# Attention logits from three products of parts, the early half of the out-projection in plain fp32, and another place for the turned values

**Profile.** How to read it: one execution, slowest core, us unless ns; L and a number is a source line. 1 busy time by engine, 2 the same in 40 slices (tenths; PEclk the granted TensorE clock), 3 DMA queues, 4 the chain that set the end, 5 groups by cost and what they waited for, 6 DMA issues and landing times. The chain is left out here.

```text
span 1207.5 us, 22046 instructions
## 1 busy us (share of the span) xinstructions
PE 1071.1 (89%) x7126; PEld 893.3 (74%) x7126; DVE 847.8 (70%) x1234; ACT 638.3 (53%) x1008; POOL 484.4 (40%) x303
## 2 busy tenths in 40 slices
PE   5899989999968978999999738999999999999994
PEld 4898988989967645766667526878777787888873
DVE  4797856564356556555554397888787989899887
ACT  5522111156532355544444226777776787878853
POOL 1121211122000225101121114878775786999960
PEclk9999989999987999999999959999999999999998
DMA  7216334332033720011111784678999878777343
GB/s 263 75 50 74 107 94 128 103 114 70 21 71 73 296 95 1 18 36 53 53 70 70 244 293 160 224 257 309 323 375 372 280 241 281 253 264 234 96 164 150
DMA packets 89478, 194.97 MB, mean 161 GB/s; under 512 B 9248, under 2 KB 32032, under 8 KB 88752
## 3 DMA queue, kind: packets, MB, share of 16 engines
q1 hardware_dynamic: 82784, 169.91, 41.0%
q0 software_dynamic: 6624, 24.12, 8.5%
HBM read 220.60 MB, written 31.51 MB: 209 GB/s over the span
## 5 line engine op out<-in xcount | busy, mean ns | idle before, releaser
L2277 PE MATMUL ps<-split 128*128 128x512 f32 x1728 | 416.6, 397 | 18.5 <-DVE split L2375 10.7
L2277 PEld LDWEIGHTS ps<-split 128*128 128x128 f32 x1728 | 320.6, 189 | 96.3 <-DVE split L2375 16.7
L2323 ACT CAST split<-weights 128x1024 fp32r (+1 forms) x288 | 298.3, 1052 | 103.9 <-PE ps L2277 86.8
L2375 DVE TENSOR_TENSOR split<-weights,split 128x1024 fp32r<-128x1024 f32 x216 | 302.3, 1452 | 48.5 <-ACT split L2323 47.8
L480 PE MATMUL ps<-xsplit,wsplit 128*128 128x384 f32 (+2 forms) x1440 | 242.3, 326 | 2.7 <-POOL wsplit L252 2.7
L2220 POOL TENSOR_TENSOR split<-weights,split 128x1024 fp32r<-128x1024 f32 x72 | 202.7, 2815 | 95.6 <-ACT split L2323 94.5
L480 PEld LDWEIGHTS ps<-xsplit,wsplit 128*128 128x128 f32 x1440 | 229.0, 191 | 3.9 <-POOL wsplit L252 3.1
L252 POOL TENSOR_TENSOR wsplit<-mem,wsplit 128x1024 fp32r<-128x1024 f32 x22 | 57.0, 2593 | 252.5 <-ACT wsplit L335 252.5
L1605 DVE TENSOR_REDUCE sml<-ps 128x1 f32<-128x1040 f32 (+7 forms) x64 | 46.5, 768 | 54.2 <-PE ps L1785 54.2
L1722 ACT COPY mem<-ps 128x512 f32<-128x512 f32 (+3 forms) x48 | 21.5, 481 | 113.4 <-PE ps L1804 75.4
L1548 POOL TENSOR_TENSOR sml<-sml 128x4 f32<-128x4 f32 x8 | 8.1, 1014 | 156.3 <-DVE sml L1626 156.3
(11 more groups left out here) (434 smaller groups left out, 1638.8 us busy)
## 6 DMA issues: line engine op xcount, KB each, us to landing
weights<-in_w_down SPq DMA_DIRECT2D x26, 2048.0 KB, 16.1
weights<-in_w_gate SPq DMA_DIRECT2D x50, 1024.0 KB
weights<-in_w_up SPq DMA_DIRECT2D x50, 1024.0 KB
mem<-in_w_in SPq DMA_DIRECT2D x22, 512.0 KB, 4.2
mem<-in_x SPq DMA_DIRECT2D x10, 512.0 KB, 3.7
mem<-in_w_out SPq DMA_DIRECT2D x1, 4096.0 KB, 14.9
h_d<-mem SPq DMA_DIRECT2D x8, 512.0 KB, 2.6
xn_d<-mem SPq DMA_DIRECT2D x8, 512.0 KB, 2.6
```

What stands on the lines that cost most here:

```text
L2277: mm = nc.tensor.matmul(ps[:, bank + h, :], x, w[place % RING][:, 512 * h:512 * h + 512], start=(k == 0 and p_ == 0), stop=(k == n - 1 and ...
L2323: nc.scalar.copy(WH[place % RING], raw(kind, k, q)).then_inc(wh_ready, 1)
L2375: nc.vector.tensor_tensor(WL[place % RING], raw(kind, k, q), WH[place % RING].bitcast(F32), ALU.subtract).then_inc(wl_dve, 1)
```

**Old kernel.**

| what | value |
|---|---|
| median of 3 runs | 1205.88 us (1202.41 to 5319.55) |
| the profiled execution | 1209.28 us, span 1207.5 us |
| mean granted TensorE clock | 0.961 of full speed |
| TensorE busy | 1071.1 us (89%) |
| VectorE / ScalarE / GpSimd busy | 847.8 (70%) / 638.3 (53%) / 484.4 us (40%) |
| plain fp32 logits (L1785), all 32 steps | 42.0 us busy in 224 records |
| recurrence (about 342 to 411 us), attention (about 419 to 680 us) | by the timeline |

**Task.**

```python
def diff_attention(zq, zk, zv, lq1, lk1, lq2, lk2, subln_g, lam_init, cos, sin):
    q = apply_rope(zq.reshape(bsz, length, 4, 2, 64), cos, sin)   # 4 heads, 2 components of 64
    k = apply_rope(zk.reshape(bsz, length, 4, 2, 64), cos, sin)
    ...
    for qs, qe in bounds:                                          # meta, then blocks of 128 queries
        s = jnp.einsum('bqhcd,bkhcd->bhcqk', q[:, qs:qe], k[:, :qe]) * scale
        p = jax.nn.softmax(jnp.where(causal, s, MASK_VALUE), axis=-1)
        a = p[:, :, 0] - lam * p[:, :, 1]
        outs.append(jnp.einsum('bhqk,bkhv->bqhv', a, v[:, :qe]))
...
    mixed = jnp.concatenate([y_ssm, y_rec, y_att], axis=-1)        # 256 + 256 + 512 wide
    h = h + mixed @ w_out
    h = h + hier_moe(rms_norm(h, norm_ffn_g), ...)
```

**Modification.** From the second query block on (step 4), logits are three fp32r products of split queries and keys instead of one plain fp32 product. The keys are split once (ScalarE casts, GpSimd subtracts, in steps 0 to 3), the queries block by block (ScalarE casts, VectorE subtracts). The early half of the out-projection goes back to plain fp32, so its four weight splits and the splits of the early part of `mixed` go away, and the other four weight splits move to steps 4 to 6. The first half of the turned values gets another buffer (the place of AK in place of AQ), so that its load waits for the first half of the last weight section only, and not for the end of the projection. The loads of AQ and AK change places.

```diff
-        VP = [view(oAQ, 2, 8 * 256), take(2, 8 * 256)]
+        VP = [view(oAK, 2, 8 * 256), take(2, 8 * 256)]
...
         def sp_hgrn(sp):
...
+            sp.wait_ge(half_used, NS - 1)
+            sp.wait_ge(y_stored, 32 * S5_T + 64)
+            sp_turned_v(sp, 0)
             sp.wait_ge(proj_done, NJ)
             sp.wait_ge(v_turned, NV)
-            sp.wait_ge(y_stored, 32 * S5_T + 64)
-            sp_turned_v(sp, 0)
             sp.wait_ge(u_done, 2)
             sp_turned_v(sp, 1)
...
             sp.wait_ge(o_done, 12)
+            sp.dma_start(AK, ak_d.rearrange("m p t -> p m t")).then_inc(akq_loaded, 16)
+            sp.wait_ge(sc_done, 16)
             sp.dma_start(AQ, aq_d.rearrange("m p t -> p m t")).then_inc(akq_loaded, 16)
-            sp.wait_ge(sc_done, 16)
-            sp.dma_start(AK, ak_d.rearrange("m p t -> p m t")).then_inc(akq_loaded, 16)
...
-        EARLY_SPLIT = True
+        EARLY_SPLIT = False
...
         def pool_attention(pool, link):
+            for h in range(4):
+                pool.wait_ge(whi_ready, key_split(h))
+                pool.wait_ge(qk_done, 2 * h + 2)
+                nc.gpsimd.tensor_tensor(KLO[:, h], AK[:, h], KHI[h].bitcast(F32), ALU.subtract).then_inc(wlo_ready, 1)
             for k in range(WSPLIT0, KD):
...
-                if n >= 4 and n % 4 == 0 and (n - 4) // 4 < NT:
-                    dve_early_mix(dve, (n - 4) // 4)
+                if n % 4 == 2 and n // 4 + 1 < NT:
+                    dve_query(dve, n // 4 + 1)
...
+                if n < 4:
+                    if n == 0:
+                        act.wait_ge(akq_loaded, 32)
+                    if n == 2:
+                        act.wait_ge(s5_done, 2)
+                    nc.scalar.copy(KHI[n], AK[:, n]).then_inc(whi_ready, 1)
+                if n % 4 == 1 and 1 <= n // 4 + 1 < NT:
+                    act_query(act, n // 4 + 1)
...
-        WO_AT = {1: (0,), 2: (1, 2), 3: (3, 4), 4: (5,), 5: (6, 7)}
+        WO_AT = {4: (4,), 5: (5,), 6: (6, 7)}
...
+        def act_query(act, p):
+            t = tile_of(p)
+            nc.scalar.copy(QHI[p % 2], AQ[:, :, P * t:P * t + P]).then_inc(xhi_ready, 1)
+
+        def dve_query(dve, p):
+            t = tile_of(p)
+            dve.wait_ge(xhi_ready, X_DONE + p)
+            nc.vector.tensor_tensor(MHIL[:, :, P * t:P * t + P], AQ[:, :, P * t:P * t + P], QHI[p % 2].bitcast(F32), ALU.subtract).then_inc(q_split, 1)
...
         def pe_logits(pe, n):
...
-                for c in range(2):
-                    R = slice(64 * c, 64 * c + 64)
-                    mm = nc.tensor.matmul(logits(c)[:, s:e], AQ[R, h, P * i:P * i + P], AK[R, h, s - lo:e - lo],
-                                          start=(e != hi), stop=True, skip_group_check=True)
-                    if e == hi:
-                        mm.then_inc(qk_done, 1)
+                if n < 4:
+                    passes = [(AQ[:, h, P * i:P * i + P], AK[:, h])]
+                else:
+                    qh, ql = QHI[n // 4 % 2][:, h], MHIL[:, h, P * i:P * i + P]
+                    passes = [(qh, KHI[h]), (qh, KLO[:, h]), (ql, KHI[h])]
+                for j, (q, key) in enumerate(passes):
+                    for c in range(2):
+                        R = slice(64 * c, 64 * c + 64)
+                        mm = nc.tensor.matmul(logits(c)[:, s:e], q[R], key[R, s - lo:e - lo],
+                                              start=(e != hi and j == 0), stop=True, skip_group_check=True)
+                        if e == hi and j == len(passes) - 1:
+                            mm.then_inc(qk_done, 1)
```

More of the change, by code:

```diff
@@ L140, in build @@
         MHIE_T, HIL_T = split_at("mix_early", 0, 4 * P), split_at("mix_late", O_X + 4 * L, 4 * X)
-        MLOE_T = split_at("mix_early_lower", MEM - 512, 512)
+        QH_T = [MHIE_T, split_at("query_higher1", MEM - 512, 512)]
+        KL_T, KH_T = split_at("key_lower", O_X, 4 * L), split_at("key_higher", 9 * 1024, 2 * L)
         WOL_T = [split_at("wo_lower%d" % k, O_C + 2 * KD * FF + 1024 * k, 1024) for k in range(KD)]
@@ L628, in build @@
         late_loaded = sem("late_loaded")
-        early_used = sem("early_used")
+        q_split = sem("q_split")
         UNITS = [(0, 3), (3, 6), (6, 8), (8, 11), (11, 14), (14, 16)]
@@ L935, in build @@
         KP = con[:, C_COS:C_END].rearrange("p (a t) -> p a t", a=2)
-        KT, KE1 = view(oAK, 2, 9 * P).rearrange("p a (t d) -> p a t d", t=9), view(oAK + 2 * 9 * P, NK, 256)
-        assert 2 * 9 * P + NK * 256 <= 4 * L
+        KT, KE1 = view(oAQ, 2, 9 * P).rearrange("p a (t d) -> p a t d", t=9), view(oAQ + 2 * 9 * P, NK, 256)
+        assert 2 * 9 * P + NK * 256 <= 4 * X
         oS = oC
@@ L940, in build @@
         PB = [[take(4, P) for _ in range(2)] for _ in range(2)]
-        VP = [view(oAQ, 2, 8 * 256), take(2, 8 * 256)]
+        VP = [view(oAK, 2, 8 * 256), take(2, 8 * 256)]
+        assert 2 * 8 * 256 <= 4 * L
         VP = [v.rearrange("p g (c v) -> p g c v", c=8) for v in VP]
@@ L1433, in build @@
         assert oS <= MEM - 512
-        MLOE = MLOE_T[:, :].rearrange("p (k q) -> p k q", k=4)
-        assert oS <= MEM
-        MHIE = MHIE_T[:, :].rearrange("p (k q) -> p k q", k=4)
+        QHI = [t[:, :].rearrange("p (h q) -> p h q", h=4) for t in QH_T]
+        KHI = [con_split[:, C_COS + L * h:C_COS + L * h + L] if h < 2 else KH_T[:, L * (h - 2):L * (h - 1)] for h in range(4)]
+        KLO = KL_T[:, :].rearrange("p (h t) -> p h t", h=4)
+        assert oAK == O_X and oHF == 9 * 1024
         MLOL = par_split[:, P_B1:P_END].rearrange("p (b h q) -> p b h q", b=2, h=4)
@@ L1450, in wo_split, with key_split @@
         def wo_split(k):
-            return W_DONE + k - WSPLIT0 + 1
+            return W_DONE + 4 + k - WSPLIT0 + 1
+        def key_split(h):
+            return W_DONE + h + 1
         def late_split(p):
@@ L1668, in act_attention @@
                     r += 1
+                if n < 4:
[6 more added lines that the diff above has]
+                    act_query(act, n // 4 + 1)
                 for k in WO_AT.get(n, ()):
                     act.wait_ge(late_loaded, 32)
-                    if k == 0:
-                        act.wait_ge(s5_done, 2)
                     nc.scalar.copy(wo_high(k), WO[:, k].rearrange("p (h n) -> p h n", h=2)).then_inc(whi_ready, 1)
@@ L1678, in act_attention @@
             assert r == len(ring)
-        WO_AT = {1: (0,), 2: (1, 2), 3: (3, 4), 4: (5,), 5: (6, 7)}
-        def early_halves(p, i):
+        WO_AT = {4: (4,), 5: (5,), 6: (6, 7)}
+        def act_query(act, p):
             t = tile_of(p)
[L1684 to L1699, removed]
+            nc.scalar.copy(QHI[p % 2], AQ[:, :, P * t:P * t + P]).then_inc(xhi_ready, 1)
[3 more added lines that the diff above has]
+            nc.vector.tensor_tensor(MHIL[:, :, P * t:P * t + P], AQ[:, :, P * t:P * t + P], QHI[p % 2].bitcast(F32), ALU.subtract).then_inc(q_split, 1)
         def dve_late_mix(dve, p):
@@ L1778, in pe_logits @@
                 pe.wait_ge(exp_done, 2 * n)
+            if n >= 4 and h == 0:
+                pe.wait_ge(q_split, n // 4)
+            if 4 <= n < 8:
+                pe.wait_ge(wlo_ready, key_split(h))
             for c in range(2):
@@ L1850, in pe_out_quarter @@
                     continue
-                x, lo = (MHIE[:, k], MLOE[:, k]) if k < 4 else (MHIL[:, k - 4, P * t:P * t + P], MLOL[:, p % 2, k - 4])
+                x, lo = (MHIL[:, k - 4, P * t:P * t + P], MLOL[:, p % 2, k - 4])
                 nc.tensor.matmul(o, x, wo_high(k)[:, h], start=(k == 0), stop=False)
@@ L1854, in pe_out_quarter @@
                 mm = nc.tensor.matmul(o, lo, wo_high(k)[:, h], start=False, stop=(k == KD - 1))
-            if q == 1:
-                mm.then_inc(early_used, 1)
             if q == 3:
```

**Forecast.** The prediction took late TensorE instructions to bound the recurrence and TensorE itself to bound attention. Its sum was 1205.9 - 6.5 (turned values) + 10.5 (early half) - 6 (logits) = about 1204 us, range 1193 to 1214.

**Outcome.** Slower: a run takes 1.2% more time than it did.

| | before | after |
|---|---|---|
| median (runs) | 1204.14 us (4, of which one took 5319.55) | 1217.63 us (4; 1209.38 to 1222.93) |
| ratio of the runs, 95% interval | | 1.012 (1.0085 to 1.0154) |
| profiled execution, span | 1209.28, 1207.5 us | 1218.24, 1216.4 us |
| TensorE busy | 1071.1 us | 1076.5 us |

The kernel became slower by 1.2%, about 14 us: outside the range of 1193 to 1214 us, though within 2%. Between the two profiled executions the span grew by 8.9 us, TensorE's busy time by 5.4 us; the rest is idle time of TensorE.

The account below looks back on a forecast made before the run.

Parts of the forecast that it names:

- There product time counts; casts and subtractions that move between engines do not: In attention: TensorE itself is the limit, 28.61 of 30 us busy at full clock, with VectorE and ScalarE at half.
- The early half in plain fp32, +10.5 us: Out-projection: 16 early quarters each cost 0.65 us more as four plain products than as twelve split ones, about 10.5 us.
- Split logits, -6 us: Attention's logits: 28 changed steps fall from 1.37 to 1.15 us each, a gain of 28 x 0.22, about 6 us.
- Turned values sooner, -6.5 us: Recurrence: first load runs under the last projection section, most of 8.1 us of stalls goes, VectorE takes over; 6.5 us kept.
- The feared case, halves of the rows one after the other: Logits: split products of the 64-row halves not side by side; step about 1.5 us, 4 us lost instead of 6 won.
- the reading as late instructions: Recurrence: TensorE's stalls of 3.20 and 4.86 us are its instructions arriving late while strided loads of turned values run.

**Why the prediction was wrong.**

The forecast was 1204 us, no change that counts, from three terms; measured were 1217.6 us beside 1204.1. The main cause of the slowdown is that TensorE waits where the new split work stands ahead of its next result in the order of another engine: with the two places moved the kernel took 1207.1 us, so they are worth some 10 of the 13.5 us. Attention from the first early quarter of the out-projection to the last late one, "the stretch" below, grew from 207.1 to 225.1 us: 10.6 us from the plain fp32 early half, which was forecast, and 10.9 us from these two waits, which was not, less 3.2 us that the split logits give back (18.3 by parts for 18.0).

- **"There product time counts; casts and subtractions that move between engines do not": this step failed.** Its ground was that VectorE and ScalarE were only half busy. The engines had slack in total, not at the places where TensorE needed their next result. The four weight casts that remain were moved to steps 4 to 6, so GpSimd, which has the weight subtractions ahead of the first block's normalisation in its program, brought that normalisation 4.59 us after TensorE stopped for it. The stop was followed by a stretch at a granted clock of 0.56, 2.9 us longer than at full clock. With the casts one step sooner, and nothing else altered, attention's stretch lost 7.6 us and the kernel took 1210.3 us. The query's subtraction (0.68 us) stands in VectorE's order ahead of the residual addition that frees the out-projection's banks; with it behind, the wait fell from 8.0 to 4.8 us, the stretch lost 3.3 us, and the kernel took 1212.7 us. Both together: 214.5 us of stretch and 1207.1 us, a ratio to before of 1.0028 (0.9995 to 1.006).
- **The early half in plain fp32, +10.5 us: right for the products, not for the kernel.** Four plain products take 3.43 to 3.53 us for 2.84 to 2.90 us as twelve split ones. Alone in the kernel before, the plain early half lengthened the stretch by 10.6 us. The whole kernel lost 4.7 us only (1208.8 us), since with the early splits a wait of 4.11 us in step 5 went too, which the forecast did not count: there VectorE's subtractions for the early half had stood ahead of the result that TensorE waited for. The Trainium skill, "FP8 and Floating Point Precision", section "TensorE Precision Notes", has true fp32 as four passes through the array. The trace comes near: about 0.86 us for a plain product, though it appears as two records only, is some 3.6 times the 0.24 us of a split one.
- **Split logits, -6 us: the gain of a step mis-sized, and the early steps left out.** The 1.37 us priced as a step with 528 keys was a step with 656. From the first logits to the next piece, a step with 656 keys fell from 1.30 to 1.10 us, close to the 0.22 us a step that were assumed; one with 528 keys fell from 1.09 to 1.03 us, and one with 144 keys rose from 0.45 to 0.49 us. Between the first and the last quarter split logits are worth 3.2 us (214.5 against 217.7 us in kernels that differ in the logits and their splits). In the early steps, where keys are split, 3.25 us are lost again (56.0 against 52.75 us). Some 2.5 us of it follow from one place where VectorE stood still beside GpSimd's key subtraction, 1.84 us for an operation that took 0.22: TensorE waited 1.6 us longer, and its next products took 1.97 us at half clock instead of 1.09. The two kernels took 1207.1 and 1206.4 us: the split logits win nothing that was measured. The Trainium skill, "SBUF — State Buffer", section "Who interferes with whom", says that a VectorE instruction with two SBUF inputs contends with a GpSimd instruction that reads SBUF, and one with at most one such input, outside the two-port modes, does not. The trace agrees: the operation that was held up multiplies two such inputs and ended with GpSimd; the reciprocal ahead of it, with one input, took 0.17 us beside the same subtraction.
- **Turned values sooner, -6.5 us: right in direction, under half the size.** Alone it made the kernel 0.26% faster (0.07 to 0.45%), about 3 us. Of the two pauses in the score products, the second went: 4.86 and 6.30 us in the two traces with the old order of loads, at most 1.09 us in the six with the new one. The first stayed, 3.27 to 4.33 us in five of those six. And the wait for the second half of the values, whose load the change leaves behind the state updates, grew from 3.05 and 1.54 us to between 2.21 and 5.65 us, which the forecast did not count. Why TensorE pauses without an event that it waits for is open: the reading as late instructions was not tested. The first pause lies behind the same record, the 77th, in all eight traces, and it is there after the change too, when the DMA engines are a quarter busy.
- **The feared case, halves of the rows one after the other, did not come:** a pass of 400 columns on both halves cost 0.18 us, 0.45 ns a column, as a pass over all rows.

That the kernel without the two waits (1207.1 us) comes within 3 us of the forecast is luck: split logits and turned values won some 9 us less than forecast, and the early half cost some 6 us less.

**What to carry to other kernels.**

When a change moves small work to an engine that is idle half the time, price its place in that engine's order: find the next result that the bound engine waits for, and ask what now stands ahead of it. A wait of the matmul engine can be dearer than it looks, since the products behind it can run at a lower clock; here 4.6 us of waiting cost 7.6. Compare landmarks inside one stretch rather than whole times: the stretch from the first to the last quarter of the out-projection took 207.1 and 207.0 us in two kernels that do the same there, and 217.7 us in two others, while 25 runs of the kernel before spread from 1194 to 1212 us.

**What the runs showed of the hardware.**

- The cost of a stop in granted clock: four plain products of 128x512 took 6.13 us behind 4.59 us of standing still (clock 0.56) and 3.60 us without it (clock 1.00). Eight products of 128x128 took 1.97 us behind a wait of 3.06 us (clock 0.50) and 1.09 us behind one of 1.44 us (clock 1.00).
- Single fp32r products on 64-row halves ran two at a time, at 0.45 ns a column for both.
- A VectorE operation on one element a partition took 1.84 us instead of 0.22 beside a GpSimd subtraction that started before it, and ended with it, in all four traces of kernels with split keys.
- The recurrence, alike in code, took 77.3 us in one trace and 70.7 in another. Pauses without a releaser in the score products differ by 1 us only (8.1 and 7.1 in all); TensorE was busy for 64.2 and 60.5 us, and from its middle on (380 to 395 us, and 374 to 387 us) the granted clock was 0.77 in the first and 1.00 in the second.
